# The order tables of a two-layer bidirectional encoder: single steps of four instruction streams moved within their stages

### Which function is being tuned?

```python
for l in range(DEPTH):                                  # DEPTH = 2
    h = _rmsnorm(x, norm1_g[l])
    z = h @ w_in[l]                                     # (B,S,6144): u v zx zg gate_A gate_B
    y_a = gelu(u) * (w_s @ layernorm(gelu(v)) + b_s)    # in chunks of 128 positions, 8 groups
    xc  = conv_b + sum(xp[:, k:k + S] * conv_w[k] for k in range(4))
    # for both directions, on xc, block-diagonal gates with 8 heads of 128:
    #   a = exp(-8 * sigmoid(xc w_r + b_r) * softplus(-lam))
    #   b = sqrt(1 - a*a) * sigmoid(xc w_i + b_i) * xc ;  h_t = a_t h_(t-1) + b_t
    y_b = (h_forward + h_backward) * gelu(zg)
    x = x + (sigmoid(z_A) * y_a + sigmoid(z_B) * y_b) @ w_out[l]
    h = _rmsnorm(x, norm2_g[l])
    gu = h @ w_ffn_in[l]                                # (B,S,5632)
    x = x + (silu(gu[..., :2816]) * gu[..., 2816:]) @ w_ffn_out[l]
return _rmsnorm(x, final_g)
```

### What was edited?

In all stages but E the tables of ScalarE, VectorE and the DMA queue are reordered within the stage, and in most of them that of GpSimd. Each stage's table holds the same steps as before; TensorE's tables stay as they are, and no instruction is added, removed or resized. Most steps move by a few places; the longest moves of ScalarE are in A0 (34 places) and M7 (25), of the DMA queue in M0 and F1 (some 40). The diff, cut to stage P and to parts of A0 and M7:

```diff
--- before.py
+++ after.py
@@ -1579,15 +1579,15 @@
         "pe": """
 tA:0,0 tA:0,1 tA:0,2 tA:0,3 tE:0 k:0,0 tH:0 z:0,0,0 z:0,0,1 z:0,0,2 z:0,0,3 z:0,0,4 z:0,0,5 z:0,0,6 z:0,0,7""",
         "act": """
-nA:0,0 cA:0,0 nA:0,1 nA:0,2 nA:0,3 nA:1,0 cA:0,1 cA:0,2 nA:1,1 cA:0,3 kx:0 cE:0 zc:0,0,0 zc:0,0,1 zc:0,0,2
-zc:0,0,3 zc:0,0,4 zc:0,0,5 xb:0,0,0,0 xb:0,0,0,1 xb:0,0,0,2""",
+nA:0,0 nA:0,1 nA:0,2 nA:0,3 nA:1,0 cA:0,0 cA:0,1 cA:0,2 cA:0,3 kx:0 cE:0 zc:0,0,0 zc:0,0,1 zc:0,0,2 xb:0,0,0,0
+zc:0,0,3 zc:0,0,4 zc:0,0,5 xb:0,0,0,1 xb:0,0,0,2 nA:1,1""",
         "dve": """
 hA:0,0 hA:0,1 hA:0,2 hA:0,3 hA:1,0 kc:0 kp:0 hz:0 cv:0,0,0 cv:0,0,1 cv:0,0,2 cv:0,0,3 cv:0,0,4 hA:1,1""",
         "pool": """
-id c0 wr0:zx,0 wr0:zx,1 pA:0,0 wr0:zx,2 wr0:zx,3 wr0:v,0 wr0:v,1 wg:0,0,0 wg:0,0,1 pA:0,1 pA:0,2 pA:0,3 pA:1,0
-wr0:u,0 wr0:ga,0 wr0:u,1 on:0,0 wr0:ga,1 pA:1,1 on:0,1 wr0:u,2 wr0:ga,2 z0 wr0:u,3""",
+c0 id wr0:zx,0 pA:0,0 on:0,0 wr0:zx,1 wr0:zx,2 wr0:zx,3 z0 on:0,1 wr0:v,0 wr0:v,1 pA:0,1 pA:0,2 wg:0,0,0
+wg:0,0,1 wr0:u,0 wr0:ga,0 pA:0,3 wr0:u,1 pA:1,0 wr0:ga,1 wr0:u,2 wr0:ga,2 wr0:u,3 pA:1,1""",
         "sp": """
-lg:0 lv:0 lxa:0,0 lxa:0,1 lxa:0,2 lxa:0,3 lxa:1,0 lxa:1,1 lxa:1,2 ls:0,0 sh:0,0 lxa:1,3 ls:0,1 lb:0""",
+lxa:0,0 lxa:0,1 lg:0 lxa:0,2 lxa:0,3 lxa:1,0 lv:0 sh:0,0 ls:0,0 ls:0,1 lxa:1,1 lxa:1,2 lxa:1,3 lb:0""",
     "A0": {
...
         "act": """
-xb:0,0,0,3 zc:0,0,6 zc:0,0,7 gv:0,0,0,0 gv:0,0,0,1 xb:0,0,0,4 cA:1,0 nA:1,2 gt:0,0,0,0 cA:1,1 gv:0,0,1,0
-gt:0,0,0,1 cA:1,2 gv:0,0,1,1 gv:0,0,2,0 nA:1,3 gv:0,0,2,1 ex:0,0,0,0 nA:2,0 gt:0,0,0,2 cA:1,3 xb:0,0,0,5
-gv:0,0,3,0 gt:0,0,0,3 gv:0,0,3,1 gt:0,0,0,4 ex:0,0,0,1 xb:0,0,0,6 xb:0,0,0,7 ex:0,0,0,2 ex:0,0,0,3 ex:0,0,0,4
-cE:1 gt:0,0,0,5 gt:0,0,0,6 tg:0,0,0 ex:0,0,0,5 zc:0,1,0 zc:0,1,1 zc:0,1,2 tg:0,0,1 tg:0,0,2 sq:0,0,0,0
...
+gt:0,0,0,1 nA:1,3 cA:1,2 ex:0,0,0,0 gt:0,0,0,2 nA:2,0 gv:0,0,2,0 xb:0,0,0,4 gv:0,0,2,1 gt:0,0,0,3 cA:1,3
+gv:0,0,3,0 gv:0,0,3,1 gt:0,0,0,4 xb:0,0,0,5 xb:0,0,0,6 nA:2,1 cE:1 ex:0,0,0,1 ex:0,0,0,2 gt:0,0,0,5 ex:0,0,0,3
+ex:0,0,0,4 ex:0,0,0,5 xb:0,0,0,7 gt:0,0,0,6 tg:0,0,0 zc:0,1,0 zc:0,1,1 sq:0,0,0,0 gt:0,0,0,7 zc:0,1,2 tg:0,0,1
+tg:0,0,2 sr:0,0,0,0 gu:0,0,0 gu:0,0,1 gu:0,0,2 zc:0,1,3 xb:0,0,1,0 xb:0,0,1,1 ex:0,0,0,6 zc:0,1,4 ex:0,0,0,7
...
         "pool": """
-ct:A,0,0 ct:A,0,1 pA:1,2 wr0:ga,3 pv:0,0,0 pA:1,3 pA:2,0 pv:0,0,1 pv:0,0,2 pv:0,0,3 ct:A,0,2 ct:A,0,3 ct:A,0,4
+ct:A,0,0 pA:1,2 wr0:ga,3 pA:1,3 pv:0,0,0 pA:2,0 pv:0,0,1 pv:0,0,2 pv:0,0,3 ct:A,0,1 ct:A,0,2 ct:A,0,3 ct:A,0,4
 ct:A,0,5 ct:A,0,6 pA:2,1""",
         "sp": """
-lxa:2,0 sxc:0,0,0 sxc:0,0,1 lxa:2,1 lxa:2,2 sh:0,1 sya:0,0,0 sya:0,0,1 sya:0,0,2 sya:0,0,3 sya:0,0,4 sxc:0,1,0
-shf:0,0,0 sya:0,0,5""",
+lxa:2,0 lxa:2,1 lxa:2,2 sxc:0,0,0 sh:0,1 sxc:0,0,1 sya:0,0,0 sya:0,0,1 sya:0,0,2 sxc:0,1,0 sya:0,0,3 sya:0,0,4
+sya:0,0,5 shf:0,0,0""",
...
     "M7": {
...
         "act": """
-gt:0,1,0,7 gu:0,0,7 gg:0,0,0 ex:0,1,0,0 ex:0,1,0,1 ex:0,1,0,2 ex:0,1,0,3 ex:0,1,0,4 ex:0,1,0,5 sq:0,1,0,0
-tb:0,0,0 tb:0,0,1 sr:0,1,0,0 gg:0,0,1 gg:0,0,2 ex:0,1,0,6 ex:0,1,0,7 sq:0,1,0,1 sr:0,1,0,1 gg:0,0,3 tb:0,0,2
-tb:0,0,3 tb:0,0,4 gg:0,0,4 gg:0,0,5 tb:0,0,5 gg:0,0,6 gg:0,0,7 tb:0,0,6 tb:0,0,7 n2:0,0,0 xb:0,1,-1,0
...
+gu:0,0,7 ex:0,1,0,0 ex:0,1,0,1 gt:0,1,0,7 ex:0,1,0,2 ex:0,1,0,3 tb:0,0,0 sq:0,1,0,0 sr:0,1,0,0 gg:0,0,0 gg:0,0,1
+ex:0,1,0,4 tb:0,0,1 ex:0,1,0,5 ex:0,1,0,6 ex:0,1,0,7 sq:0,1,0,1 sr:0,1,0,1 gg:0,0,2 gg:0,0,3 gg:0,0,4 tb:0,0,2
+tb:0,0,3 tb:0,0,4 tb:0,0,5 gg:0,0,5 gg:0,0,6 gg:0,0,7 tb:0,0,6 tb:0,0,7 n2:0,0,0 n2:0,0,1 c2:0,0,0 n2:0,0,2
+n2:0,0,3 c2:0,0,1 c2:0,0,2 c2:0,0,3 sg:0,0,0 sg:0,0,1 sg:0,0,2 sg:0,0,3 sg:0,0,4 kx:1 car:0,1,0 sg:0,0,5
+xb:0,1,-1,0 sg:0,0,6 sg:0,0,7 sg:0,0,8 sg:0,0,9 sg:0,0,10 xb:0,1,-1,1 xb:0,1,-1,2 gt:0,1,-1,0 gt:0,1,-1,1
...
         "pool": """
-p2:0,0,0 wg:1,1,0 wg:1,1,1 on:1,0 p2:0,0,1 p2:0,0,2 p2:0,0,3 ct:M,0,0 ct:M,0,1 on:1,1 ct:M,0,2 ct:M,0,3 ct:M,0,4
+on:1,0 p2:0,0,0 p2:0,0,1 wg:1,1,0 wg:1,1,1 p2:0,0,2 p2:0,0,3 ct:M,0,0 ct:M,0,1 ct:M,0,2 ct:M,0,3 on:1,1 ct:M,0,4
...
```

More of the change, by code:

```diff
@@ L1627 @@
         "act": """
[L1628 to L1632, removed]
@@ new lines @@
+sq:0,0,0,0 zc:0,1,1 tg:0,0,0 tg:0,0,1 gt:0,0,0,7 zc:0,1,2 sr:0,0,0,0 gu:0,0,0 tg:0,0,2 gu:0,0,1 zc:0,1,3
+ex:0,0,0,4 xb:0,0,1,0 ex:0,0,0,5 ex:0,0,0,6 ex:0,0,0,7 gu:0,0,2 gu:0,0,3 tg:0,0,3 zc:0,1,4 xb:0,0,1,1 xb:0,0,1,2
+sq:0,0,0,1 tg:0,0,4 gu:0,0,4 nA:2,1 tg:0,0,5 gu:0,0,5 zc:0,1,5 zc:0,1,6 sr:0,0,0,1 gu:0,0,6 tg:0,0,6 xb:0,0,1,3
+zc:0,1,7 tg:0,0,7""",
+        "dve": """
+hA:1,1 i2:0,0,-1,5 a2:0,-1,6 i2:0,0,-1,6 i2:0,0,-1,7 bn:0,0,0,0 bn:0,0,0,1 a1:0,-1,7 hA:1,2 a2:0,-1,7 cv:0,0,5
+bn:0,0,1,0 hA:1,3 bn:0,0,1,1 ag:0,0,0 cv:0,0,6 cv:0,0,7 ag:0,0,1 hA:2,0 vn:0,0,0 i1:0,0,0,0 vn:0,0,1 i1:0,0,0,1
@@ new lines @@
+zc:0,1,4 tg:0,0,3 xb:0,0,1,0 gt:0,0,0,7 tg:0,0,4 gu:0,0,4 xb:0,0,1,1 xb:0,0,1,2 zc:0,1,5 ex:0,0,0,4 ex:0,0,0,5
+ex:0,0,0,6 ex:0,0,0,7 tg:0,0,5 gu:0,0,5 zc:0,1,6 tg:0,0,6 sq:0,0,0,1 gu:0,0,6 sr:0,0,0,1 zc:0,1,7 xb:0,0,1,3
+tg:0,0,7""",
+        "dve": """
+hA:1,1 a2:0,-1,6 i2:0,0,-1,5 i2:0,0,-1,6 i2:0,0,-1,7 a1:0,-1,7 a2:0,-1,7 hA:1,2 cv:0,0,5 cv:0,0,6 hA:1,3
+bn:0,0,0,0 bn:0,0,0,1 ag:0,0,0 bn:0,0,1,0 bn:0,0,1,1 cv:0,0,7 ag:0,0,1 vn:0,0,0 i1:0,0,0,0 vn:0,0,1 i1:0,0,0,1
+i1:0,0,0,2 i1:0,0,0,3 i1:0,0,0,4 i1:0,0,0,5 bn:0,0,2,0 bn:0,0,2,1 ag:0,0,2 bn:0,0,3,0 bn:0,0,3,1 ag:0,0,3
@@ new lines @@
+tg:0,0,2 ex:0,0,0,4 ex:0,0,0,5 ex:0,0,0,6 ex:0,0,0,7 gu:0,0,0 gu:0,0,1 xb:0,1,0,0 gu:0,0,2 sq:0,0,0,1 sr:0,0,0,1
+tg:0,0,3 tg:0,0,4 gu:0,0,3 xb:0,1,0,1 xb:0,1,0,2 tg:0,0,5 gu:0,0,4 car:0,0,0 gt:0,1,0,0 gt:0,1,0,1 gt:0,1,0,2
+xb:0,1,0,3 xb:0,1,0,4 xb:0,1,0,5 gu:0,0,5 gt:0,1,0,3 gt:0,1,0,4 gt:0,1,0,5 xb:0,1,0,6 xb:0,1,0,7 gu:0,0,6
+gt:0,1,0,6 tg:0,0,6 tg:0,0,7""",
+        "dve": """
+a2:0,-1,6 i2:0,0,-1,5 i2:0,0,-1,6 i2:0,0,-1,7 a1:0,-1,7 a2:0,-1,7 i1:0,0,0,0 cv:0,0,5 cv:0,0,6 cv:0,0,7
+bn:0,0,0,0 bn:0,0,0,1 bn:0,0,1,0 i1:0,0,0,1 ag:0,0,0 bn:0,0,1,1 ag:0,0,1 i1:0,0,0,2 i1:0,0,0,3 vn:0,0,0 vn:0,0,1
@@ L1700 @@
+i1:0,0,0,4 bn:0,0,2,0 i1:0,0,0,5 bn:0,0,2,1 bn:0,0,3,0 ag:0,0,2 bn:0,0,3,1 ag:0,0,3 i1:0,0,0,6 i1:0,0,0,7
+vn:0,0,2 vn:0,0,3 i2:0,0,0,0 i2:0,0,0,1 i2:0,0,0,2 i2:0,0,0,3 a1:0,0,0 a1:0,0,1 a1:0,0,2 a2:0,0,0 a2:0,0,1
+a2:0,0,2 i2:0,0,0,4 i2:0,0,0,5 i2:0,0,0,6 i2:0,0,0,7 a1:0,0,3 a1:0,0,4 a2:0,0,3 i1:0,1,0,0 a2:0,0,4 i1:0,1,0,1
+i1:0,1,0,2 i1:0,1,0,3 a1:0,0,5 i1:0,1,0,4 a2:0,0,5 a1:0,0,6 a2:0,0,6 i1:0,1,0,5 i1:0,1,0,6""",
         "pool": """
-pv:0,0,0 pv:0,0,1 pv:0,0,2 pv:0,0,3 zl""",
+zl pv:0,0,0 pv:0,0,1 pv:0,0,2 pv:0,0,3""",
@@ new lines @@
+sg:0,0,11 sg:0,0,12 sg:0,0,13 gt:0,1,-1,2 xb:0,1,-1,3 gt:0,1,-1,3 xb:0,1,-1,4 xb:0,1,-1,5 sg:0,0,14 sg:0,0,15
+ex:0,1,-1,0 gt:0,1,-1,4 sg:0,0,16 sg:0,0,17 xb:0,1,-1,6 gt:0,1,-1,5 ex:0,1,-1,1 ex:0,1,-1,2 sg:0,0,18 sg:0,0,19
+ex:0,1,-1,3 gt:0,1,-1,6 xb:0,1,-1,7 sq:0,1,-1,0 gt:0,1,-1,7 ex:0,1,-1,4 ex:0,1,-1,5 ex:0,1,-1,6 ex:0,1,-1,7
+sg:0,0,20 sg:0,0,21 sr:0,1,-1,0 sq:0,1,-1,1 sr:0,1,-1,1 car:0,1,-1 n1:0,0""",
+        "dve": """
+i1:0,1,0,7 a1:0,0,7 a2:0,0,7 i2:0,1,0,0 i2:0,1,0,1 m2:0,0,0 m1:0,0,0 m2:0,0,1 m1:0,0,1 m3:0,0,0 m3:0,0,1
@@ new lines @@
+i2:0,1,0,2 i2:0,1,0,3 i2:0,1,0,4 m2:0,0,2 m2:0,0,3 m1:0,0,2 m2:0,0,4 m3:0,0,2 m1:0,0,3 m1:0,0,4 m3:0,0,3
+m3:0,0,4 i2:0,1,0,5 i2:0,1,0,6 i2:0,1,0,7 m2:0,0,5 m2:0,0,6 m1:0,0,5 m1:0,0,6 m2:0,0,7 m3:0,0,5 m3:0,0,6
+m1:0,0,7 m3:0,0,7 oa:0,0,0,0 oa:0,0,0,1 oa:0,0,1,0 oa:0,0,1,1 oa:0,0,2,0 h2:0,0,0 oa:0,0,2,1 oa:0,0,3,0
+oa:0,0,3,1 h2:0,0,1 h2:0,0,2 h2:0,0,3 f1:0,0,0 f1:0,0,1 f2:0,0,0 f2:0,0,1 kc:1 f1:0,0,2 f1:0,0,3 f2:0,0,2
+f2:0,0,3 kw:1,0 f1:0,0,4 f1:0,0,5 f2:0,0,4 f2:0,0,5 kp:1 f1:0,0,6 f1:0,0,7 f2:0,0,6 f2:0,0,7 f1:0,0,8 f1:0,0,9
@@ new lines @@
+c1:1,2 c1:1,3 tb:0,0,3 tb:0,0,4 gg:0,0,5 zc:1,1,0 tb:0,0,5 zc:1,1,1 zc:1,1,2 xb:1,1,1,0 zc:1,1,3 gg:0,0,6
+gg:0,0,7 tb:0,0,6 zc:1,1,4 tb:0,0,7 zc:1,1,5 zc:1,1,6 zc:1,1,7 xb:1,1,1,1 xb:1,1,1,2 n2:0,0,0 n2:0,0,1
+gv:1,1,0,0 gv:1,1,0,1 gv:1,1,1,0 gv:1,1,1,1 gt:1,1,1,0 xb:1,1,1,3 xb:1,1,1,4 ex:1,1,1,0 c2:0,0,0 n2:0,0,2
+gt:1,1,1,1 gv:1,1,2,0 gv:1,1,2,1 n2:0,0,3 gt:1,1,1,2 c2:0,0,1 gv:1,1,3,0 gv:1,1,3,1 c2:0,0,2 gu:1,1,0 gt:1,1,1,3
+xb:1,1,1,5 gt:1,1,1,4 tg:1,1,0 xb:1,1,1,6 xb:1,1,1,7 gu:1,1,1 gu:1,1,2 tg:1,1,1 tg:1,1,2 gt:1,1,1,5 ex:1,1,1,1
@@ new lines @@
+ex:1,1,1,2 ex:1,1,1,3 gt:1,1,1,6 gu:1,1,3 tg:1,1,3 gu:1,1,4 gt:1,1,1,7 c2:0,0,3 tg:1,1,4 gu:1,1,5 sq:1,1,1,0
+tg:1,1,5 gu:1,1,6 tg:1,1,6 gu:1,1,7 sr:1,1,1,0 tg:1,1,7 sg:0,0,0 sg:0,0,1 sg:0,0,2 sg:0,0,3 ex:1,1,1,4
+ex:1,1,1,5 ex:1,1,1,6 ex:1,1,1,7 sq:1,1,1,1 sg:0,0,4 sg:0,0,5 sr:1,1,1,1 sg:0,0,6 sg:0,0,7 sg:0,0,8 sg:0,0,9
+sg:0,0,10 xb:0,1,-1,0 xb:0,1,-1,1 xb:0,1,-1,2 xb:0,1,-1,3 car:1,1,1 gt:0,1,-1,0 sg:0,0,11 gt:0,1,-1,1 sg:0,0,12
+sg:0,0,13 gt:0,1,-1,2 ex:0,1,-1,0 ex:0,1,-1,1 gt:0,1,-1,3 sg:0,0,14 ex:0,1,-1,2 xb:0,1,-1,4 xb:0,1,-1,5
@@ new lines @@
+sg:0,0,15 sg:0,0,16 sg:0,0,17 gt:0,1,-1,4 xb:0,1,-1,6 xb:0,1,-1,7 gt:0,1,-1,5 ex:0,1,-1,3 ex:0,1,-1,4
+sq:0,1,-1,0 sg:0,0,18 sg:0,0,19 gt:0,1,-1,6 sg:0,0,20 sr:0,1,-1,0 ex:0,1,-1,5 sg:0,0,21 gt:0,1,-1,7 ex:0,1,-1,6
+ex:0,1,-1,7 sq:0,1,-1,1 sr:0,1,-1,1 car:0,1,-1 n1:0,0""",
+        "dve": """
```

(41 more changed lines are left out.)

534 lines of the change are left out of this document (226 added, 308 removed).

### Where does the old version spend its time?

The page is one execution under the profiler, slowest core; times in us unless marked ns, Lnnn a source line. Parts: engine busy times, 40 slices in busy tenths (PEclk is TensorE's granted clock), DMA queues, the critical chain, the costliest instruction groups (busy, mean ns, idle before and its releaser), DMA issues.

```text
span 3975.8 us, 60970 instructions; the slowest of 8 cores (3947.6 to 3975.8 us)
## 1 busy us (share of the span) xinstructions
PE 3693.1 (93%) x17826; PEld 1681.4 (42%) x17826; DVE 2485.4 (63%) x3626; ACT 2137.8 (54%) x3223; POOL 345.6 (9%) x594
## 2 busy tenths in 40 slices
...
GB/s 201 143 143 172 176 152 191 215 203 218 219 217 256 241 251 234 263 221 241 249 255 231 229 214 216 162 217 194 234 236 223 204 225 209 207 252 178 219 173 111
DMA packets 366961, 834.06 MB, mean 210 GB/s; under 512 B 37216, under 2 KB 152112, under 8 KB 357808
## 3 DMA queue, kind: packets, MB, share of 16 engines
...
HBM read 747.22 MB, written 204.48 MB: 239 GB/s over the span
## 4 chain that ended last, share of the span: by engine, by line
PE 71%; ACT 9%; DMA 8%; issue 6%; DVE 5%; SPq 1%; POOL 1%; ACTq 0%; DVEq 0%; POOLq 0%
PE pfall L477 45%; PE pfall L633 15%; PE pfall L605 5%; PE pfall L557 2%; PE pfall L543 2%; DMA HF<-ib 2%; PE pfall L614 1%; ACT ra L817 1%; DVE xm L981 1%; ACT ra L810 1%; DMA YA<-guth 1%; DMA wr<-WB 1%; DMA ya<-YA 1%; ACT xm L832 1%; DMA hf<-HF 1%
## 5 line engine op out<-in xcount | busy, mean ns | idle before, releaser
L477 PE MATMUL pfall<-hTa,wr 128*128 128x512 bf16 x3712 | 828.9, 381 | 21.3 <-ACT bg L870 9.7
L477 PE MATMUL pfall<-hTb,wr 128*128 128x512 bf16 x2816 | 620.3, 380 | 2.7 <-ACT hTb L898 1.5
L633 PE MATMUL pfall<-wr,ff 128*128 128x512 bf16 x2816 | 612.0, 379 | 0.4 <-DVE ff L1122 0.4
L477 PEld LDWEIGHTS pfall<-hTa,wr 128*128 128x128 bf16 x3712 | 361.9, 98 | 455.0 <-issue 34.7
L477 PEld LDWEIGHTS pfall<-hTb,wr 128*128 128x128 bf16 x2816 | 274.9, 98 | 338.3 <-issue 12.1
L633 PEld LDWEIGHTS pfall<-wr,ff 128*128 128x128 bf16 x2816 | 275.5, 98 | 332.4 <-issue 0.9
L477 PE MATMUL pfall<-h,wr 128*128 128x512 bf16 x1664 | 382.7, 384 | 20.8 <-ACT h L906 12.4
L1113 DVE SCALAR_TENSOR_TENSOR sgf<-sgf,pfall 128x512 f32<-128x512 f32 x176 | 120.5, 686 | 301.4 <-ACT sgf L914 301.3
L1009 DVE TENSOR_TENSOR_SCAN ib<-ra,car,ib 128x512 f32<-128x512 f32 x224 | 287.5, 1283 | 24.1 <-DVE ib L1000 0.9
L810 ACT ACTIVATE ra<-pfall,hbias 128x512 f32<-128x512 f32 x256 | 177.1, 692 | 170.2 <-PE pfall L543 168.9
L914 ACT ACTIVATE sgf<-pfall 128x512 f32<-128x512 f32 x176 | 104.4, 596 | 305.2 <-PE pfall L477 268.1
...
## 6 DMA issues: line engine op xcount, KB each, us to landing
...
ya<-YA SPq DMA_DIRECT2D x128, 256.0 KB, 7.2
...
```

What stands on the lines that cost most here:

```text
L477: ins = e.matmul(out, lhsT=w(k), rhs=h[:, k, lo:lo + TT], start=(k == 0), stop=(k == KC - 1))
L633: ins = e.matmul(P.psum(first), lhsT=P.ff[f][:, s * 128:(s + 1) * 128], rhs=w[:, f - 4 * ch, :], start=(f == 0), stop=(f == FC - 1))
```

### How fast was the old version?

| quantity | value |
|---|---|
| median of 3 runs | 4062.51 us |
| lowest and highest of the 3 | 3982.57 and 4535.19 us |
| the profiled execution, its own time | 3977.34 us |
| its span, slowest core (1) | 3975.8 us |
| spans of the other cores | 3947.6 to 3974.6 us |
| mean granted TensorE clock of core 1 | 0.973 |
| TensorE busy | 3693.1 us (93%) |
| VectorE busy | 2485.4 us (63%) |
| ScalarE busy | 2137.8 us (54%) |
| GpSimd busy | 345.6 us (9%) |
| HBM traffic over the span | 239 GB/s |

### What did the forecast say?

TensorE was taken to bound the kernel from the backward stages on, less ahead of them. 7 us at the start and 13 us in A0 to M7 made 20 us off 3977 to 3983 us: 3960 us, range 3920 to 3998 us.

### Did it help?

The edit cost 0.66% of the run time.

The changed kernel is slower: its runs come out at 1.0066 times those of the kernel before, 95% interval 1.0048 to 1.0083. That is about 26 us. The profiled execution took 4001.2 us (before: 3977.34 us) and its slowest core 3999.3 us (3975.8 us).

What follows compares the result with a forecast made beforehand.

Steps and rivals of the forecast that it cites:

- the start: Start of the kernel and stage P: about 3 us from requesting x earlier and about 4 us from ScalarE's order, 7 us.
- the stages A0 to M7: Stages A0 to M7: no single wait decides; gain put at about a tenth of the idle time there, some 13 us.
- Requesting x ahead of the gain and the small vectors: Stage P: x's first rows no longer stand behind requests that began at about 1 us; some 3 us won.
- The 4 us for doing the second sum of squares ahead of the first copy: Stage P: ScalarE sums the second block's squares before copying the first; about 4 us of ScalarE's and TensorE's waits come back.
- a risk there: First weights: three of their four casts now stand behind the first norm factor, named as a way to a slower kernel.
- The backward stages: Backward stages and after: TensorE busy 391.97 of 400 us from 1800 to 2200 us, so reordering other streams wins little.
- 1% more idle time over the last 3000 us: Backward stages onward: reordered streams open new waits for TensorE; one per cent more idle would give about 4005 us.

### Why was the prediction wrong?

The prediction was 3960 us in a range of 3920 to 3998 us, 20 us faster than before: 7 us from the start and 13 us from the stages A0 to M7. The profiled execution took 4001.2 us and the kernel is 26 us slower (ratio 1.0066, interval 1.0048 to 1.0083). The main cause of the slowdown is one step of GpSimd's table in stages A1 to A5: the norm factor pA:2,1, moved behind the weight casts (DMA transfers that GpSimd issues). The casts then go out ahead of small stores whose buffers ScalarE needs. Moved alone in the old kernel, it lengthened these five stages from 388.3 to 419.7 us; in the changed kernel they took 416.4 us, and with the step put back 397.8 us.

- **Stages A0 to M7, forecast 13 us gained: the step that failed.** The prediction took a tenth of TensorE's idle time as a gain, since no single wait decided there. That is no mechanism, and the sign was wrong: A0 to M7 lost 34.3 us on the mean core, 28.1 us of it in A1 to A5 at one spot of the tile. GpSimd's step had waited for ScalarE until 61 us into the stage and so held five weight casts back. Without it four of them went out at 36 us, ahead of the first gMLP store. That store landed 2.0 us after its issue before and 10.9 us after (medians). ScalarE waited for it, and TensorE stood 3.9 us for ScalarE. A stage got 5.6 us longer, 4.2 us by idle time of TensorE and 1.4 us by busy time, at a mean clock of 0.93 instead of 0.94. Holding the casts by another wait until 68 us, behind the first and the third store, with all tables as changed, gave 392.0 us for the five stages and a kernel at 0.9952 times the old one (0.998 without one outlying execution of the old kernel). Holding them to 60 us only moved the wait from the first store to the third. With the old tables of ScalarE, VectorE and the DMA queue in these stages, and GpSimd's changed one, they took 419.1 us.
- **Why a store is late behind the casts.** The stores are issued by SyncE and the casts by GpSimd, on two queues, and yet they delay each other. The Trainium skill, page "DMA: Bandwidth & Descriptors", section "Queues, rings and completion order", says that each DMA engine takes turns packet by packet between the queue rows it has work for. The traces agree that the two queues delay each other: 2.0 us to landing without the casts in flight, 10.9 us with them. They don't show the turns, and no run varied the size of the casts or of their packets, so what sets the delay stays open.
- **The start, forecast 7 us gained.** Requesting x ahead of the gain and the small vectors was put at 3 us. The first rows of x were there 11.3 us earlier on the cores compared (4.80 us instead of 16.09 us): the request went out 3.7 us earlier, and the transfer took 3.7 us instead of 11.3 us. One weight cast was in flight beside it instead of two, and the other loads stood behind it; which of the two made it shorter wasn't tried. The first transposition came 9.5 us earlier on the mean core. The 4 us for doing the second sum of squares ahead of the first copy didn't come: that copy now stood behind five sums, some of them waiting for their own rows of x, and the second transposition came 7.9 us behind the first, 6.3 us before. Then the time won ran into the weights. TensorE was ready 8.5 us earlier for the first projection's weights, but their last cast landed only 2.5 us earlier (32.9 us instead of 35.4 us), and TensorE stood 0.72 and 3.15 us for the last two. The prediction had named a risk there, for casts moved behind the first norm factor, but these two had stood behind it before; what it left out is the landing of the weights as the next limit. Stage A0 began 4.5 us earlier. It then lost 6.6 us: a load of weights that waits for another to land stood ahead of three loads of x, and ScalarE stood 12.87 us for one of these. Moving that load behind them took A0 from 108.4 to 101.0 us. Start, P and A0 together lost 2.2 us.
- **The backward stages.** The prediction said that little could be won there, and as the way to a slower kernel it named 1% more idle time over the last 3000 us, about 4005 us in all, which its own range did not take in. The measured time came near that figure by another path: from M6 on the mean core gained 13.4 us. M5 to M1 did lose 7.5 us, 0.7% of 1137 us, and F0 to F7 moved by under 3 us each. M6 gained 16.1 us and M7 lost 6.1 us, more than the prediction allowed a backward stage either way. In M6 TensorE's longest wait, 9.7 us for ScalarE, shrank to 2.6 us. These stages were read from the trace and not tried alone; with pA:2,1 alone moved in the old kernel M6 took 260.5 us (259.3 us before, 243.3 us with the whole change), so the gain of M6 comes from other moves.
- **The total is a small rest of larger terms.** On the mean core: -9.5 at the start, +11.6 in P and A0, +28.1 in A1 to A5, and -13.8 behind A5, in all +16.4 us; the slowest core lost 23.5 us.

About 2 us a stage of A1 to A5 stayed when only the norm factor was put back, and 0.7 us when the casts were held to 68 us, though the casts went out at nearly the same time in both (from 67.2 and 67.7 us on). What makes the difference wasn't tried. Nor was it tried which of the moves gives the gain of M6.
